# Attention scores by 64-row matmuls that alternate between the halves of the array

### What does this kernel compute?

```python
# a: sliding window, 16 query heads on 4 key heads     b: one causal block of 256, 8 heads
s = jnp.einsum("bnqhgd,bnkhd->bnhgqk", qb, kb).astype(jnp.float32) * (HEAD_DIM ** -0.5)
s_own = jnp.einsum("bhqd,bhkd->bhqk", qx, k_own).astype(jnp.float32) * scale + ...
# c: 8 heads on a shared latent, masked to the keys that an indexer chose
s = (jnp.einsum("bqhc,bqkc->bhqk", qx, c_sel).astype(jnp.float32) * scale + btT[...])
p = jax.nn.softmax(...)      # then p @ v, gated, projected, added to x
x = x + peer_ffn(rmsnorm(x, g_ffn), ...)
```

### What was edited?

The query tile holds each pair once, without zeros, and each score matmul takes 64 rows: partitions 0 to 63 for the first head, 64 to 127 for the second. The two heads alternate, with the token tile as the outer loop. ScalarE copies the pair's keys from the key tile, at an address that the loop computes, to a fixed tile `k_st`, and the queries in one copy instead of two. The clear of the query tile at the start is gone, and with it one signal.

```diff
-    q_st = at("q_st", 182, [P, 2, 2, T])
+    q_st = at("q_st", 182, [P, 2, T])
+    k_st = at("k_st", 184, [P, 2, T])
...
             def queries(par):
+                key = T * i if kind == "a" else 2 * T * i + T * ((KT_B if kind == "b" else KT_C) + par)
+                gate_on(act, s_done, 2 * b + (par - 1), k_pass)
+                nc.scalar.activation(k_st[:, par], kT[:, span(key, T)], ACT.Copy)
                 act.wait_ge(blk_done, n0 + (par + 1))
-                wait(act, s_done, 2 * b + (par - 1))
-                nc.scalar.activation(q_st[0:64, par, 0], ps[0:64, J + par, 0:T], ACT.Copy).then_inc(q_ready, 1)
-                nc.scalar.activation(q_st[64:P, par, 1], ps[64:P, J + par, 0:T], ACT.Copy).then_inc(evac_done, 1)
+                nc.scalar.activation(q_st[:, par], ps[:, J + par, 0:T], ACT.Copy).then_inc(evac_done, 1)
...
-        nc.vector.memset(q_st[:, :, :, :], 0.0).then_inc(pads_ok, 1)
...
-                    pe.wait_ge(pads_ok, 2)
+                    pe.wait_ge(pads_ok, 1)
...
             def scores(par):
-                pe.wait_ge(q_ready, 2 * b + (par + 1))
                 pe.wait_ge(evac_done, n0 + (par + 1))
                 wait(pe, s_read, 2 * b + par)
-                key = T * i if kind == "a" else 2 * T * i + T * ((KT_B if kind == "b" else KT_C) + par)
-                for hh in range(2):
-                    nc.tensor.matmul(ps[:, S_BANK + hh, 0:T], q_st[:, par, hh, P:T], kT[:, span(key, T)], start=True, stop=True)
-                    last = nc.tensor.matmul(ps[:, S_BANK + hh, T:3 * P], q_st[:, par, hh, 0:P], kT[:, span(key, P)], start=True, stop=True)
+                for t in (1, 0):
+                    for hh in range(2):
+                        rows = slice(HD * hh, HD * hh + HD)
+                        keys = k_st[rows, par, 0:T if t else P]
+                        last = nc.tensor.matmul(ps[:, S_BANK + hh, 0:T] if t else ps[:, S_BANK + hh, T:3 * P], q_st[rows, par, P * t:P * t + P], keys,
+                                                start=True, stop=True)
                 last.then_inc(s_done, 1)
```

More of the change, by code:

```diff
@@ L365, in build @@
     mask_ok = sem("mask_ok")
-    q_ready = sem("q_ready")
+    k_pass = sem("k_pass")
     s_done = sem("s_done")
```

### What does the profiler show before the change?

How to read it: one execution, slowest core, us unless ns; L and a number is a source line. 1 busy time by engine, 2 the same in 40 slices (tenths; PEclk the granted TensorE clock), 3 DMA queues, 4 the chain that set the end, 5 groups by cost and what they waited for, 6 DMA issues and landing times.

```text
span 2048.6 us, 28555 instructions
## 1 busy us (share of the span) xinstructions
PE 1809.2 (88%) x11068; PEld 1614.6 (79%) x11068; DVE 1535.7 (75%) x2027; ACT 904.1 (44%) x1449; POOL 538.3 (26%) x426
## 2 busy tenths in 40 slices
PE   6999999999999999957776344599999999999997
PEld 6999999999999887856775234488878888888886
DVE  5464444344465548999999999877888889999997
ACT  5444444444444441122322999733333343434443
POOL 0000000001044003433333577122121114445441
PEclk9999999999999999978888556799999999999999
DMA  9566556555466869999999999498999999999994
GB/s 318 158 170 175 159 166 173 170 162 172 143 186 221 313 246 419 380 423 388 392 384 379 391 392 386 178 345 344 397 401 383 395 369 388 400 405 401 397 400 190
DMA packets 293543, 627.88 MB, mean 306 GB/s; under 512 B 10364, under 2 KB 223405, under 8 KB 234958
## 3 DMA queue, kind: packets, MB, share of 16 engines
q0 software_dynamic: 48400, 343.95, 42.1%
q1 hardware_dynamic: 244558, 282.20, 40.3%
q10 hardware_dynamic: 496, 0.58, 0.1%
HBM read 622.45 MB, written 8.44 MB: 308 GB/s over the span
## 4 chain that ended last, share of the span: by engine, by line
PE 66%; DVE 20%; DVEq 6%; issue 4%; DMA 2%; ACT 1%; POOL 1%; SPq 0%; ACTq 0%; POOLq 0%
PE ps L1948 34%; PE ps L1610 23%; DVE u_ring L1435 10%; DVEq L1390 6%; PE ps L1790 4%; PE ps L1776 1%; DVE pick L1423 1%; PE ps L1715 1%; DMA v_raw<-in_peer_v 1%; PE ps L1696 1%; DVE ones_d L1471 1%; DMA raw<-in_w_in 1%; DVE ones_d L1465 1%; PE ps L1705 1%; DVE pick L1420 1%
## 5 line engine op out<-in xcount | busy, mean ns | idle before, releaser
L1198 DVE TENSOR_TENSOR w_lo<-raw,w_hi 128x2048 fp32r<-128x2048 f32 x112 | 259.1, 2313 | 325.7 <-ACT w_hi L729 325.6
L1610 PE MATMUL ps<-act_hi,w_hi 128*128 128x256 f32 x1536 | 440.3, 287 | 4.9 <-DVE act_lo L1323 2.9
L1610 PE MATMUL ps<-act_hi,w_lo 128*128 128x256 f32 x1536 | 434.6, 283 | 0.0
L1610 PE MATMUL ps<-act_lo,w_hi 128*128 128x256 f32 x1536 | 434.5, 283 | 0.0
L1133 ACT ACTIVATE v_hi<-v_raw 128x2048 fp32r<-128x2048 f32 x128 | 245.6, 1918 | 403.2 <-PE ps L1948 203.6
L1948 PE MATMUL ps<-v_hi,c_hi 128*128 128x512 f32 x1024 | 403.8, 394 | 2.8 <-DVE c_lo L1508 2.8
L1948 PE MATMUL ps<-v_hi,c_lo 128*128 128x512 f32 x1024 | 402.8, 393 | 0.0
L1948 PE MATMUL ps<-v_lo,c_hi 128*128 128x512 f32 x1024 | 401.3, 392 | 0.0
L1435 DVE CUSTOM_DVE_ANT_0 u_ring<-u_ring,ps 128x2048 f32<-128x2048 f32 x156 | 352.8, 2277 | 12.0 <-DMA u_ring<-in_peer_u,idx_all 11.7
L1504 DVE TENSOR_TENSOR v_lo<-v_raw,v_hi 128x2048 fp32r<-128x2048 f32 x128 | 293.1, 2290 | 68.6 <-ACT v_hi L1133 68.1
L729 ACT ACTIVATE w_hi<-raw 128x2048 fp32r<-128x2048 f32 x112 | 214.1, 1911 | 262.6 <-PE ps L1610 217.8
(11 more groups left out here) (244 smaller groups left out, 2185.1 us busy)
## 6 DMA issues: line engine op xcount, KB each, us to landing
v_raw<-in_peer_v SPq DMA_DIRECT2D x128, 1024.0 KB, 7.5
raw<-in_w_in SPq DMA_DIRECT2D x80, 1024.0 KB
raw<-in_w_out SPq DMA_DIRECT2D x16, 1024.0 KB
wq<-in_peer_w_q SPq DMA_DIRECT2D x8, 2048.0 KB, 12.5
raw<-in_w_br_a SPq DMA_DIRECT2D x16, 512.0 KB
bias_by_query<-bias_by_distance POOLq DMA_DIRECT2D x1, 4096.0 KB, 19.8
bias_st<-bias_by_query POOLq DMA_DIRECT2D x16, 256.0 KB, 4.7
raw<-in_w_br_b SPq DMA_DIRECT2D x16, 256.0 KB
```

The costliest lines, as they stand in the source:

```text
L1198: nc.vector.tensor_tensor(w_lo[:, j % NHL], raw[:, j % NRAW], w_hi[:, j % NHL].bitcast(F32), ALU.subtract).then_inc(lo_done, 1)
L1610: last = nc.tensor.matmul(out_ap, w_parts[wp][:, slot, k], act_parts[ap][:, k], start=(k == k0 and m == 0), stop=(k == k1 - 1 and m == 2))
```

### What were the times without the change?

| what | value |
|---|---|
| median of 3 runs | 2051.78 us (2050.13 to 2053.61) |
| profiled execution, its own time | 2049.88 us |
| its span | 2048.6 us |
| granted TensorE clock, mean | 0.938 |
| TensorE matmul busy | 1809.2 us, 88% |
| VectorE / ScalarE / GpSimd busy | 1535.7 / 904.1 / 538.3 us |

### What was expected?

TensorE was taken to bound the stage from 142 to 524 us. Each of 16 score blocks was to fall from 1.30 to 0.8 us, saving 8 us in all, with nothing counted for copies or clear: 2043.8 us, between 2040.0 and 2048.2.

### Faster or slower?

About level: a run takes 0.22% less time than it did.

| what | before | after |
|---|---|---|
| median of 14 runs each | 2053.82 us | 2048.85 us |
| ratio | | 0.9978, 95% interval 0.997 to 0.9986 |
| span of the profiled execution | 2048.6 us | 2048.9 us |
| TensorE matmul busy | 1809.2 us | 1811.1 us |
| VectorE / ScalarE busy | 1535.7 / 904.1 us | 1533.7 / 901.0 us |

What follows compares the result with a forecast made beforehand.

Steps and rivals of the forecast that it cites:

- TensorE bounds this stage: Stage from 142 to 524 us: TensorE busy 382.00 of 382.00 us, so time saved in score blocks comes off the end.
- the halves overlap: Score blocks: 64-row passes alternating between array halves run side by side, judged from late matrices' passes 0.061 us apart.
- the estimate for full overlap: Score block with fully overlapped halves: 4 x 0.108 + 4 x 0.061 = 0.68 us.
- a block would come to 0.8 us: Score block: 0.8 us instead of 1.30, so 0.5 us saved, times 16 = 8 us.
- the term: Score block's two ends: one half stands idle for about a pass, 0.1 to 0.2 us.
- the sum: Score blocks: 1.30 us down to 0.8 us each, 0.5 us saved, times 16 = 8 us.
- The milder rival: Score block ends: changing between 128 and 64 rows drains the array, some 0.2 us each; 2048 us or more; no separate chance.
- ScalarE's copies stay off the path: ScalarE: two 64-row copies become two of 128 rows; queries copied 3 us early, 3.17 us idle, so neither reaches the path.
- the cleared query tile counts for nothing: Kernel start: the clear of the query tile goes; nothing was counted for it.
- the slower outcome: Score blocks: no overlap, 8 loads of 0.19 us ahead of passes, 24 us more, about 2076 us; slower given 0.03.

### Why the gain was forecast almost twice too large

The main cause of the outcome: running two heads' score matmuls side by side on the two halves of the array saves 0.65 us in each of the 16 blocks, and the changes between 128-row and 64-row matmuls at the ends of each block give 0.39 us of it back. 0.27 us is left, 16 x 0.27 = 4.3 us in the trace and 4.5 us (2.9 to 6.2) in the timed runs, where 8 us were forecast. Of the distance between the forecast of 2043.8 and the measured 2048.85 us the smaller gain makes 3.0 us (the medians differ by 4.97 us where 8 were forecast); the rest is that the kernel before itself ran at 2053.82 us in the longer series and not at 2051.78. The measured time lies 0.65 us above the range, which ended at 2048.2 us; this shift of 2.0 us alone is more than that, so the time by itself says little of the mechanism. Both terms of the gain were measured alone. With both heads put on the same half (the first head's scores computed twice), so that only the overlap was gone, a block and its ends took 1.935 instead of 1.285 us (0.65 us more), and the kernel was 0.31% slower than before. With the same matmuls split in two by three projection matmuls, so that each block had one more way out and in, it took 0.40 us more, and the kernel was 0.2% slower than before; the added way out and in stood behind no wait for a signal.

- That TensorE bounds this stage, so that time saved in a score block goes off the end: right. Its busy time was 382.00 of 382.00 us before and after, and the trace's 4.3 us came out in the timed runs.
- That the halves overlap, read from the 64-row matmuls of a later stage (at 1311.75 us, 16 passes of 128 columns 0.061 us apart, where full-height ones are 0.11 us apart): right, and the overlap is full. The matmuls of that stage alternate between the halves in the program too, and with both heads on one half 64-row passes of 128 columns came 0.11 us apart (starts 1176, 1285, 1398, 1509 ns), so 0.061 us is not the pace of one half. In the changed kernel passes start in pairs 6 ns apart, and the pairs are as far apart as single full-height passes, 216 and 109 ns. With every score pass done twice, the eight added passes cost 0.656 us, where 0.68 us was the estimate for full overlap.
- That a block would come to 0.8 us, with 0.1 to 0.2 us lost at its ends because both passes of a matmul go to the same half in order, so that one half idles: this step failed, in its reason and in its size. No half idles at the ends while the other works; the first pair of passes and the last one each start within 7 ns. With the first head's matmuls all put ahead of the second's, the kernel took the same time (2049.19 us, ratio to before 0.9977), with the second head's first passes (222 and 542 ns) ahead of the first head's last ones (745 ns and later), if the matmuls reached TensorE in the order of the source: each half then worked through its own matmuls. What is lost is 0.39 us, two to four times the term (the sum held 0.8 - 0.68 = 0.12 us of it), and both halves lose it together, 0.19 us at each change of height. There the weight load, which ran 118 to 119 ns ahead on the way in before, starts within 2 ns of its matmul, and one load is 0.18 to 0.19 us long. That this bare load is the whole of the loss is a reading of the trace; no run shows it apart.
- Nearly half of that loss (0.18 of 0.39 us) lies outside the place where it was looked for. The chain of waits puts 0.85 us on the block, close to the 0.8 us forecast; but the 48 projection matmuls behind it take 5.94 us where they took 5.76. The sum priced the block and took its neighbour as fixed. The 64-row matmuls of the later stage could not have shown this: they follow one another and don't stand between full-height matmuls.
- The milder rival, that the change between 128 and 64 rows drains the array, at some 0.2 us at both ends, and the time is 2048 us or a little more, had the place and the size right: 0.19 us measured at each change. The prediction names no row for its 0.2 us, and whether the array drains there, no run shows. It had been kept as the rival and left out of the sum.
- That ScalarE's copies stay off the path: right. With the copy of the keys alone added to the old kernel the time was the same (ratio 0.9998, 0.9989 to 1.0008), and in the changed kernel both copies were done over 3 us before TensorE read them.
- That the cleared query tile counts for nothing: no run tests it alone. The first score block began at 141.92 us before and, in five kernels without the clear, at 141.58 to 143.28 us, so the traces show no gain from it.
- That the slower outcome, in which the halves do not overlap and all eight weight loads of a block stand bare ahead of their passes (24 us in all), would not come: right. The halves overlapped, and a load starting within 2 ns of its own matmul came only at the two changes of height of a block; the loads inside it ran ahead (at 202 us the second pair's, at 316 and 322 ns, for matmuls at 529 and 536 ns).

What stays open: why the load waits at a change of height (on the way in 0.33 us behind the load ahead of it, where it came 0.12 us behind it before), whether in the array or in the queue ahead of it. No run here tells that apart. A kernel with both pairs' scores in one block, which would halve the number of changes, was not tried.

The profiled spans, 2048.6 and 2048.9 us, hide the gain, since one execution against one says little here: the timed runs of the kernel before spread from 2049.73 to 2058.11 us. In the profiled pair the changed kernel began its first score block 1.36 us later, though the code ahead of it does almost the same, gained 4.1 us between the first and the last, and lost the rest after the attention stage, where the code is unchanged: it was 3.1 us ahead when the next projections began (554.63 against 557.74 us) and 0.3 us behind at the end. The other kernels' first blocks, from 141.58 to 143.23 us, scatter as widely, so the 1.36 us need not be an effect of the change.

### What carries over to other kernels?

In these kernels matmuls of 64 rows on the two halves of the array overlapped fully, in both orders that were tried (pairs 6 or 13 ns apart, each 216 or 109 ns after the last in the middle of a block). But each island of them between full-height matmuls cost about 0.4 us (0.38 to 0.40 us measured), 0.18 us of it on the full-height matmuls behind. From this follows, as an estimate, that an island must replace more than 2 x 0.39 = 0.78 us of full-height passes to break even; here it replaced 1.3 us and gained 0.27. Put such work into few, long islands, price the neighbour's first matmuls as well as the block, and, for gains of a few us in two thousand, read the stage's windows in the trace and let timed runs judge the end.

### What did the runs show that was not expected?

- Each half takes its own matmuls, not held to the program's order across the two (if the source's order is the order in which they arrive): with the first head's four passes ahead of the second's, the window was 1292 ns against 1285 with the heads alternating, and the pairs started 13 instead of 6 ns apart.
- A change of height costs the same with and without overlap: 384 ns with all passes on one half (1935 against 1551.5), 397 ns for an added way out and in. Each change delays two matmuls, not one: the first by 0.09 us and the second by 0.10 us.
- A 64-row pass on one half is as long as a 128-row pass: 216 ns for 256 columns, 109 for 128.
